# One weight load moved ahead of four others, and idle TensorE products added in two stages of a hybrid decoder step

**Profile.** One profiled execution on the slowest core, in us unless ns is written; L12 is line 12 of the kernel. 1 busy time (PEld: TensorE's weight loads), 2 busy tenths in 40 slices (PEclk: granted clock), 3 DMA queues, 4 the chain that ended last, 5 costly groups with the idle time before them and its releaser, 6 DMA issues. The chain is left out here.

```text
span 700.3 us, 18736 instructions; the slowest of 8 cores (682.7 to 700.3 us)
## 1 busy us (share of the span) xinstructions
PE 616.6 (88%) x8079; PEld 587.8 (84%) x8079; DVE 387.5 (55%) x795; ACT 253.2 (36%) x520; POOL 96.4 (14%) x176
## 2 busy tenths in 40 slices
PE   3997999999899976698778899787789999999994
PEld 2997999999799976688778898665479999999994
DVE  4776588886977613476666686274311355550033
ACT  6733352452454200343333343155413532231132
POOL 0000035134343500001221100110000011010000
PEclk9999999999999995999999999999989999999997
DMA  6722032245223376903443100030013999888941
GB/s 201 219 61 90 31 111 71 105 111 146 81 76 129 128 177 170 276 34 93 124 123 104 61 4 4 13 70 0 1 49 90 310 344 287 289 269 272 280 148 32
DMA packets 49410, 90.76 MB, mean 130 GB/s; under 512 B 8496, under 2 KB 30256, under 8 KB 49328
## 3 DMA queue, kind: packets, MB, share of 16 engines
q1 hardware_dynamic: 45360, 75.91, 36.9%
q0 software_dynamic: 3968, 13.66, 5.6%
HBM read 78.63 MB, written 10.92 MB: 128 GB/s over the span
## 5 line engine op out<-in xcount | busy, mean ns | idle before, releaser
L289 PE MATMUL fr_proj<-fr_Hh,fr_wh 128*128 128x344 f32 (+2 forms) x392 | 126.9, 324 | 4.3 <-DVE fr_wl L479 4.3
L289 PE MATMUL fr_proj<-fr_Hl,fr_wh 128*128 128x344 f32 (+2 forms) x392 | 124.5, 317 | 0.0
L289 PE MATMUL fr_proj<-fr_Hh,fr_wl 128*128 128x344 f32 (+2 forms) x392 | 124.4, 317 | 0.0
L1612 PE MATMUL tl_acc<-tl_xg,weights 128*128 128x136 f32 x704 | 81.9, 279 | 1.4 <-DMA weights<-dram_w_up 1.4
L1612 PEld LDWEIGHTS tl_acc<-tl_xg,weights 128*128 128x128 f32 x704 | 81.7, 190 | 1.6 <-issue 1.6
L289 PEld LDWEIGHTS fr_proj<-fr_Hh,fr_wh 128*128 128x128 f32 x392 | 74.5, 190 | 7.8 <-DVE fr_wl L479 5.0
L289 PEld LDWEIGHTS fr_proj<-fr_Hl,fr_wh 128*128 128x128 f32 x392 | 74.5, 190 | 0.2
L289 PEld LDWEIGHTS fr_proj<-fr_Hh,fr_wl 128*128 128x128 f32 x392 | 74.4, 190 | 0.0
L1059 ACT ACTIVATE rc_z<-rc_lz 128x256 f32<-128x256 f32 x64 | 24.6, 384 | 66.7 <-DVE rc_um L998 51.0
L998 DVE TENSOR_TENSOR rc_um<-rc_lz,shared 128x256 f32<-128x256 f32 x64 | 26.7, 417 | 29.1 <-PE rc_lz L877 28.4
L381 ACT ACTIVATE fr_wh<-fr_raw 128x1024 fp32r<-128x1024 f32 x21 | 22.2, 1055 | 55.7 <-PE fr_proj L289 48.3
(11 more groups left out here) (325 smaller groups left out, 1264.4 us busy)
## 6 DMA issues: line engine op xcount, KB each, us to landing
weights<-dram_w_up SPq DMA_DIRECT2D x44, 512.0 KB, 6.1
fr_raw<-dram_w_in SPq DMA_DIRECT2D x26, 512.0 KB, 5.0
weights<-dram_w_down SPq DMA_DIRECT2D x16, 448.0 KB, 5.0
fr_X<-dram_xT SPq DMA_DIRECT2D x8, 515.0 KB, 5.5
rc_chunk<-dram_rw SPq DMA_DIRECT2D x4, 1024.0 KB, 10.8
weights<-dram_w_o SPq DMA_DIRECT2D x8, 512.0 KB, 10.5
weights<-dram_w_down SPq DMA_DIRECT2D x8, 512.0 KB, 5.1
weights<-dram_w_gate SPq DMA_DIRECT2D x8, 512.0 KB, 5.2
```

The costliest lines, as they stand in the source:

```text
L289: last = nc.tensor.matmul(home(n)[:, 0:size], w[:, b, k], x[:, k, at:at + size], start=(k == 0 and q == 0), stop=(k == KD - 1 and q == 2))
L1612: last = nc.tensor.matmul(out, ring[:, n % W_RING, k], x, start=(k0 + k == 0), stop=(k0 + k == KTOTAL[kind] - 1))
```

**Starting point.**

- median of 3 runs: 699.52 us (696.21 to 704.46)
- profiled execution: 702.25 us; slowest core's span 700.3 us (cores 682.7 to 700.3)
- busy TensorE / VectorE / ScalarE: 88% / 55% / 36% of the span
- mean granted clock of the slowest core: 0.963
- granted clock, 255 to 260 us: 0.96
- granted clock, 260 to 280 us: 0.50
- granted clock, 280 to 285 us: 0.99
- DMA share of 16 engines, 250 to 270 us in steps of 5: 0.69, 1.05, 0.87, 0.43
- DMA share, 280 to 300 us in steps of 5: 0.87, 0.86, 0.97, 0.79
- recurrence, second group of steps (`i == 1`): starts at 278.6 us
- gap ahead of a TensorE group at 288.12 us: 2.02 us, ended by "issue"
- last front eviction ends: 265.75 us
- last recurrence copy ends, attention starts: 452.09 us, 453.2 us
- `keep_warm` of 8 products at full clock (16 records): 1.95 us
- product line L1253 of the attention, 510.13 us, at clock 0.50: 3.64 us for 64 records
- product line L1259, 514.29 us, clock rising: 2.58 us for 64 records

**Task.**

```python
def _layer(x, pe, lp, lam_init, attend, shift0, wkv0, conv0):
    h = _rmsnorm(x, lp['g_mix_pre'])
    proj = h @ lp['w_in']                       # 1024 -> 3328
    q, k, v, pr = jnp.split(proj, IN_SPLITS, axis=-1)
    ...
    o_att = attend(q, k4, v, lam)               # softmax(q1 k1) - lam * softmax(q2 k2), times v
    o_att = (_rmsnorm(o_att, lp['g_subln']) * (1.0 - lam_init)).reshape(b, t, D_ATT)
    o_rwkv, shift_new, wkv_new = _rwkv_group(pr, shift0, wkv0, lp)   # delta rule, 8 heads of 64
    mix = jnp.concatenate([o_att.astype(x.dtype), o_rwkv], axis=-1) @ lp['w_o']
    x = x + _rmsnorm(mix, lp['g_mix_post'])
    f, conv_new = _conv_ffn(_rmsnorm(x, lp['g_ffn_pre']), conv0, lp)
    ...
```

**Patch.** The fetch of the last weight tile is issued ahead of the loads `pair0` and `sample_kv`, which now follow the loop. In the recurrence 8 products into a bank that is not yet in use come first, and 4 more ahead of each of the 8 steps of the opening. In the attention 14 products into the free half of the output bank stand between the wait for the former output and the wait for the copied weights of each head.

```diff
                     sp.dma_start(masks, a["masks"]).then_inc(arrived["masks"], 16)
-                    sp.dma_start(homes[0][:, 0:2], o["rw"][:, 0:2, :, 0:2 * C]).then_inc(arrived["pair0"], 16)
-                    sp.dma_start(sample[:, 2:4], o["rw"][:, 2:4, :, SAMPLE:SAMPLE + C]).then_inc(arrived["sample_kv"], 16)
                 fetch(t + RAW)
+            sp.dma_start(homes[0][:, 0:2], o["rw"][:, 0:2, :, 0:2 * C]).then_inc(arrived["pair0"], 16)
+            sp.dma_start(sample[:, 2:4], o["rw"][:, 2:4, :, SAMPLE:SAMPLE + C]).then_inc(arrived["sample_kv"], 16)
             sp.dma_start(homes[0][:, 2:4], o["rw"][:, 2:4, :, 0:2 * C]).then_inc(arrived["pair0_kv"], 16)
             sp.dma_start(homes[1], o["rw"][:, :, :, 2 * C:4 * C]).then_inc(arrived["pair1"], 16)
             sp.wait_ge(S["mixed"], 14)
...
             turned = local = 0
+            spare = sy[:, 0:2].rearrange("p n t -> p (n t)")
+            keep_warm(nc, spare, big, 8)
             for i in range(TURNS + 1):
                 for step, c, n in steps(i):
                     b = c % 2
+                    if i == 0:
+
+                        keep_warm(nc, spare, big, 4)
                     if step == "first":
...
             def values(h):
                 if h:
                     pe.wait_ge(S["o_kept"], h)
+                keep_warm(nc, pv[:, P:2 * P], ident, 14)
                 for n in range(NKB):
```

**Effect.** Change in run time: +0.58%.

The changed kernel took 702.51 us in the median of 20 runs against 699.51 us for the kernel before, 20 runs as well; the ratio is 1.0058 with a 95% interval of 1.0034 to 1.0081. It is slower by about 4 us (0.0058 x 699.5), less than 1%. The ratio leaves out the two slow executions of each kernel (722.77 and 725.83 us before, 718.48 and 734.18 us after), so it need not be the quotient of the two medians. The profiled execution's slowest core spans 700.7 us.

A forecast was written before the change was run, and what follows sets the result against it. Each changed place was held bound by something else, the front by pair 1's load with the shift store queued behind. Front 0, opening +7, issue gaps -3, attention +1 make +5, less 1 for a steadier clock: 703.5 us, range 695 to 711.

The forecast's parts named there:

- The 1 us taken off for a steadier clock elsewhere: Outside the three changed places: 1 us subtracted from the sum of +5 for what a steadier clock may give.
- The front gains nothing: Front's end: products end perhaps 5 us sooner, but pair 1's load and the queued shift store hold its close; credited 0.
- The forecast's other way: Front closes with its last products, 5 us earlier; delayed recurrence meets neither issue gap (5.6 us); time about 693 us.
- The opening costs 7 us: Recurrence's opening: first 8 products cost about 3.9 us, next 32 about 8; second group starts near 286, not 278.6: +7.
- The clock was expected to rise some 5 us sooner: Recurrence's opening: the earlier clock rise saves roughly half of 8 us of real products.
- Three us come back in the issue gaps: Later in the recurrence: unexplained TensorE issue gaps of 2.02 and 3.55 us absorb part of the delay; 3 us back.
- The attention loses 1 us: Attention: 14 products of 3.4 us against gaps of 2.20, 2.38 and 0.57 us; net over the heads +1 us.
- charged head 1's value products with 1.1 us: Attention, head 1: the added products make it lose 1.1 us.
- credited the sample's products with 1.5 us of half clock spared: Attention, after head 3: its added products spare half clock in the products of the sample, about 1.5 us back.
- head 3: Attention, last head: its 14 added products lose 2 us, before the credit of about 1.5 us for the sample's products.

**Why the prediction was right in direction and size, and where its steps missed.**

The forecast was 703.5 us, within 1% of before and on the slow side; the kernel took 702.51 us, a ratio of 1.0058 (1.0034 to 1.0081). The main cause of the loss is the 32 products that nobody reads, put 4 each ahead of the 8 steps of the recurrence's opening. With the whole set of 40 opening products (8 first, then the 32) added alone to the kernel before, the ratio was 1.0062; with the 40 taken out of the changed kernel it was 0.9997; with the 32 alone taken out it was 0.9984. The number came out closer than its terms, and that is partly luck: by the profiles the opening cost 1.45 us more than the 7 us charged, and the attention 1.55 us less than the 1 us charged. The 1 us taken off for a steadier clock elsewhere had no row behind it; the tail, which the change leaves alone, took 168.05 us before and 168.0 after.

**The front gains nothing: right.** The forecast said that the last weights would come sooner, but that the front closes with the store of the shift output, which stands in the SyncE queue behind the 1,024 KB load of pair 1. The last weight tile's products did come 5.3 us sooner after the long products (7.6 to 2.3 us), and the wait for the recurrence grew by 4.75 us (4.0 to 8.75). With the store issued ahead of the loads it landed in 2.0 us instead of 9.7, the wait fell to 1.8 us, and the kernel took 0.9960 of before. So the wait was the store's. The forecast's other way, a front that closes with its last products, was priced at about 693 us; by its own terms it is 695.9, since 3 of the 5.6 us of gaps were already taken back in the 703.5. "DMA: Bandwidth & Descriptors" in the Trainium skill, under "Two DMAs through the same engine are not ordered", says that within one queue of one DMA engine descriptors start in order, though pipelined; the 9.7 and 2.0 us agree with a small transfer that starts behind a large one.

**The opening costs 7 us: right in mechanism, somewhat too small.** It measured 8.45 us (8.9 to 17.35). In the kernel before, TensorE waited for VectorE only twice in the whole opening (slowest core; columns are start us, duration us, engine, line, operation and, in brackets, the idle time before and what ended it):

```profile
271.36 1.12 PE L877 MATMUL rc_lz<-shared 64*64 64x64 f32 x16 [0.70 <-DVE rc_zf L1019]
...
274.34 1.12 PE L877 MATMUL rc_lu<-rc_ut,rc_zf 64*64 64x64 f32 x16 [1.02 <-DVE rc_a L1028]
```

That is 1.7 us, on the other cores 1.7 to 1.9 (with the first 8 products alone 2.1 on the core where the opening ran at full clock), and in the changed kernel it is 0; the 40 products could fill no more than about 2 us, while at full clock 4 of them take 1.09 us ahead of a step of 0.61 us. Full clock does not rescue it: with the store early and the clock up from the start the opening still took 15.25 us. The clock was expected to rise some 5 us sooner, and did so with all 40 products, by 5.3 us in the median of eight cores (9.8 to 4.5). With the first 8 alone it rose early on five cores, fell back on four of these within the opening, and on three did not rise before 12.2 us. "TensorE: Matmul & The Clock Gate" in the Trainium skill, under "Part 1: The HAM clock gate", says that the throttled state is the default and activity releases it. The traces agree in that with all 40 products the clock rose 3.2 to 5.6 us into the recurrence on the eight cores, against 7.5 to 10.6 before.

**Three us come back in the issue gaps: right in size by the profiles, wrong in mechanism.** The forecast took the 3 us from two gaps of 2.02 and 3.55 us in which TensorE waited for nothing visible. In the profiles the rest of the recurrence, behind its opening, did shrink, from 167.95 to 164.9 us. But the sum of such gaps there, by the waits view and as a mean of eight cores, was 15.0, 13.1 and 13.0 us in the three kernels without opening products and 14.0, 12.1, 12.1 and 13.8 in the four profiles with all of them: 0.7 us less in the mean. TensorE's busy time fell by more, from 145.3 to 143.7 us, and its waits for other engines by 0.7 (6.6 to 6.0). Together this is the 3.0 us between the means, 166.2 and 163.2. In the same groups the time at half clock in this stretch fell from 9.7 to 7.6 us, but only from 0.7 to 0.3 in its first 8 us, so the start of the second group at half clock explains little of it. The profiles of one group differ among themselves by as much: with the attention products alone, where the recurrence is that of before, its rest took 164.75 us in the median against 167.95. So this split is a reading of the traces, and what gave the time back stays open. That something does come back is seen in the times: the opening grew by 8.05 us when its products were added alone, and the kernel by about 4.3 (1.5 to 7.1 by the interval of its ratio).

**The attention loses 1 us: not borne out, and by the profiles wrong in sign.** It took 65.55 us instead of 66.1. With its products added alone to the kernel before it took 65.0, and the ratio was 0.9976 (0.9946 to 1.0006): no loss of 1 us, while a gain is not clear of the noise. The failed step is the one that charged head 1's value products with 1.1 us and credited the sample's products with 1.5 us of half clock spared. It was read from the slowest core, where head 1 ran at full clock, 2.02 us, and the sample's first products at half clock, 3.64. On six of the eight cores before, head 1 took 2.93 to 3.65 us, so the 14 products paid there; and on five of eight the sample's products took 1.95 us already, while after the change six of eight took 3.27 to 3.62. From the first to the last value products the attention gained 1.4 us in the median (32.8 to 31.4); the way from its start to the first lost 0.65 (20.9 to 21.55), and the way from the last to the end of the sample's products 0.45 (7.8 to 8.25). The term was also added up too low: by the forecast's own figures head 3, with a gap of 0.57 us for 3.4 us of products, loses 2.8 us and not 2.

**What to carry to other kernels.**

Products that nobody reads pay only where the engine idles anyway: compare their time with the idle time in the rows first, here 1.7 us of gaps against 32 products of 0.27 us, 8.7 us in all. Before a load is moved forward, look for what closes the stage: a 14 KB store behind the loads of its queue held all engines, and moving that one issue turned 1.0058 into 0.9960. And where a core's state varies from core to core, as the clock did in the attention and behind the first 8 products of the opening, read the rows of all cores, not of the slowest.

**What the runs showed of the hardware that was not expected.**

The same eight 128x128 products without a gap, 3.6 to 3.8 us long, did not have the same effect on all cores: behind them the granted clock stood at 1.00 from 3.2 to 5.0 us after their start on five cores, and at 0.50 until 12.2 to 13.0 us on three. On four of the five it fell back to 0.50 at 7.5 to 8.4 us, about the time of a wait for VectorE of 1.4 us, which the fifth had as well. With 4 products ahead of every step it rose 3.2 to 5.6 us after the first of them on all eight cores and stayed up through the opening. In the attention, where 14 products (3.3 us) follow other work without a gap, the value products of the four heads took 1.95 us on all cores, which is full clock, but the products of the sample a few us later took 3.27 to 3.62 us on six of eight.

The issue of the 14 KB store occupied the SyncE queue for 5.79 us behind the loads and for 0.34 us ahead of them. A long issue may thus be a sign of a full queue; no run here isolates that.
